# Last tile: w_out and FFN1 whole, on x times g2, with the second norm's squared factor applied to FFN2's result

**Profiler page.** The page is one execution under the profiler, slowest core; times in us unless marked ns, Lnnn a source line. Parts: engine busy times, 40 slices in busy tenths (PEclk is TensorE's granted clock), DMA queues, the critical chain, the costliest instruction groups (busy, mean ns, idle before and its releaser), DMA issues.

```text
span 1085.4 us, 16740 instructions; the slowest of 8 cores (1078.7 to 1085.4 us)
## 1 busy us (share of the span) xinstructions
PE 1014.8 (93%) x5308; PEld 480.5 (44%) x5308; DVE 515.9 (48%) x775; ACT 499.5 (46%) x807; POOL 466.2 (43%) x479
## 2 busy tenths in 40 slices
PE   4898897879999999999999999999999999999997
PEld 1343333334444445444444454444444444474456
DVE  2879997664655414236554143355651432440013
ACT  3888983484545534234455342344554333233211
POOL 1243245346439844215288532062686430426400
PEclk9999999899999999999999999999999999999999
DMA  8899989555969994476467845763777466569632
GB/s 180 240 232 187 196 146 129 105 185 117 193 141 159 164 220 116 175 261 175 101 143 146 181 112 174 249 193 111 154 148 165 117 173 214 118 116 160 164 105 78
DMA packets 25924, 174.78 MB, mean 161 GB/s; under 512 B 2896, under 2 KB 5072, under 8 KB 6992
## 3 DMA queue, kind: packets, MB, share of 16 engines
q0 software_dynamic: 8976, 73.93, 42.2%
q1 hardware_dynamic: 16000, 93.50, 26.2%
q10 hardware_dynamic: 864, 6.29, 1.4%
HBM read 229.28 MB, written 27.26 MB: 236 GB/s over the span
## 4 chain that ended last, share of the span: by engine, by line
PE 73%; DVE 7%; issue 6%; DMA 5%; ACT 5%; POOL 3%; DVEq 0%; ACTq 0%; POOLq 0%; SPq 0%
PE psF L903 19%; PE psF L890 16%; PE psP L726 11%; PE psP L748 8%; PE psF L849 3%; DMA sb_wring<-scr 3%; PE psF L726 3%; PE psX L841 3%; PE psY L841 2%; DVE sb_R L1506 2%; DMA sb_wring<-wblk 2%; ACT L957 1%; PE psS L716 1%; PE psP L882 1%; PE psF L882 1%
## 5 line engine op out<-in xcount | busy, mean ns | idle before, releaser
L890 PE MATMUL psF<-sb_h,sb_wring 128*128 128x512 bf16 x976 | 221.1, 379 | 2.5 <-ACT sb_rl L1226 2.2
L903 PE MATMUL psF<-sb_hid,sb_wring 128*128 128x512 bf16 x928 | 209.6, 379 | 0.0
L1965 POOL TENSOR_TENSOR sb_hid<-sb_rl 128x512 bf16<-128x512 f32 x128 | 137.5, 1078 | 128.3 <-ACT sb_rl L1226 125.5
L726 PE MATMUL psP<-sb_h,sb_wring 128*128 128x512 bf16 x608 | 151.7, 389 | 13.2 <-DVE sb_h L1456 8.9
L748 PE MATMUL psP<-sb_wring,sb_h 128*128 128x512 bf16 x592 | 143.2, 386 | 11.8 <-DMA sb_wring<-scr 7.0
L890 PEld LDWEIGHTS psF<-sb_h,sb_wring 128*128 128x128 bf16 x976 | 95.0, 98 | 118.9 <-issue 5.3
L1226 ACT ACTIVATE sb_rl<-psF 128x512 f32<-128x512 f32 x124 | 73.6, 596 | 140.8 <-PE psF L890 107.9
L903 PEld LDWEIGHTS psF<-sb_hid,sb_wring 128*128 128x128 bf16 x928 | 88.3, 98 | 98.6
L726 PEld LDWEIGHTS psP<-sb_h,sb_wring 128*128 128x128 bf16 x608 | 59.7, 99 | 93.9 <-issue 30.1
L1620 DVE TENSOR_TENSOR sb_x<-psF,sb_x 128x512 f32<-128x512 f32 x53 | 36.5, 689 | 133.2 <-PE psF L903 119.9
L748 PEld LDWEIGHTS psP<-sb_wring,sb_h 128*128 128x128 bf16 x592 | 57.6, 99 | 83.2 <-issue 18.8
(11 more groups left out here) (225 smaller groups left out, 1468.4 us busy)
## 6 DMA issues: line engine op xcount, KB each, us to landing
sb_wring<-scr SPq DMA_DIRECT2D x67, 1024.0 KB, 7.1
sb_wring<-wblk POOLq DMA_DIRECT2D x52, 1024.0 KB, 11.6
scr<-wblk POOLq DMA_DIRECT2D x13, 1024.0 KB, 18.0
sb_x<-xt SPq DMA_DIRECT2D x10, 1024.0 KB, 18.1
outT<-sb_x ACTq DMA_DIRECT2D x6, 1024.0 KB, 6.7
scr<-sb_wring SPq DMA_DIRECT2D x5, 1024.0 KB, 31.1
sb_x<-xt POOLq DMA_DIRECT2D x2, 1280.0 KB, 9.0
sb_x<-xt SPq DMA_DIRECT2D x4, 512.0 KB, 8.2
```

What stands on the lines that cost most here:

```text
L726: ins = pe.matmul(out, lhsT=w3[:, c, cols], rhs=h1(st)[:, c, :], start=(c == 0), stop=(c == 7))
L890: ins = pe.matmul(out, lhsT=w3[:, c, (u % 4) * 128:(u % 4 + 1) * 128], rhs=H[1][:, c, :], start=(c == 0), stop=(c == 7))
L903: ins = pe.matmul(out, lhsT=w3[:, f, :], rhs=hid[:, f, :], start=(f == 0), stop=(f == 31))
L1965: p.tensor_tensor(out=hid[:, u, :], in0=rl[u % 2], in1=rl[u % 2], op=ALU.mult).then_inc(sems["p_hid"], 1)
```

**Starting point.**

| | before |
|---|---|
| median of 3 runs | 1087.5 us (1085.76 to 1087.59) |
| the profiled execution's own time | 1086.92 us |
| span of its slowest core (core 7) | 1085.4 us (cores 1078.7 to 1085.4) |
| TensorE busy, share of span | 1014.8 us, 93% |
| TensorE's granted clock, mean | 0.984 of full speed on that core |
| VectorE / ScalarE / GpSimd busy | 515.9 / 499.5 / 466.2 us |
| last tile's w_out starts | 942.05 us |
| last tile's last FFN2 matmul ends | 1076.95 us |

**Reference program.**

```python
def rmsnorm(x, g):
    y = x * lax.rsqrt(jnp.mean(x * x, axis=-1, keepdims=True) + EPS)
    return y * g

x  = x + m @ w_out                                  # 1024 x 1024
h2 = rmsnorm(x, norm2_g)
x  = x + jnp.square(jax.nn.relu(h2 @ w_ff1)) @ w_ff2  # 1024 -> 4096 -> 1024
return rmsnorm(x, norm_f_g)
```

**Patch.** In the last tile w_out runs as eight units of 512 tokens, as in the other tiles. FFN1's input is x times g2, without the norm's factor, made by VectorE right behind each residual. The squares of the second norm are summed in pairs as in the other tiles; its factor is now 1/(mean + eps) (Exp with -1.0), written by ScalarE behind the second relu. As relu(r a) squared is r squared times relu(a) squared for positive r, FFN2's result is multiplied by that factor on VectorE before it is added to x. All 32 FFN1 units run whole. FFN2 and the final norm keep their halves.

```diff
     for st in range(NST, NALL):
...
-        if not nx:
-            break
         for j in range(8):
             do("wo", st, j)
             if j in (3, 5, 7):
                 do("n2", st, j // 2 - 1)
+        if not nx:
+            break
...
     st = LAST
-    for i in range(16):
-        do("woh", st, i)
-        if i >= 1:
-            do("n2a" if i <= 8 else "n2b", st, (i - 1) % 8)
-    for u in range(SPLIT_U):
-        do("f1a", st, u)
-        if u == 0:
-            do("n2b", st, 7)
     for u in range(32):
         do("f1", st, u)
+        if u in (0, 1):
+            do("n2", st, 3 + u)
...
             def norm(nm, st):
...
-                a.activation(out=rstd[w], in_=rstd[w], func=AF.Exp, scale=-0.5).then_inc(sems["a_rs"], 1)
+                power = -1.0 if (nm, st) == ("n2", LAST) else -0.5
+                a.activation(out=rstd[w], in_=rstd[w], func=AF.Exp, scale=power).then_inc(sems["a_rs"], 1)
...
             def relu(st, u):
                 n = 32 * (st - NST) + u
                 q.wait_ge("pe_f1", n + 1)
+                if st == LAST and u == 0:
+                    q.wait_ge("p_sq", sum_no["n2", LAST, 5] + 1)
...
             def last_ffn():
-                tables(LN)
                 for c in range(8):
-                    square_half("n2a", c)
-                square_half("n2b", 0)
-                norm_half("n2a")
-                for c in range(1, 8):
-                    square_half("n2b", c)
-                norm_half("n2b")
+                    square("n2", LAST, c)
                 for u in range(32):
                     relu(LAST, u)
+                    if u == 1:
+                        norm("n2", LAST)
...
+            def plain_h(c):
+
+                q.wait_ge("pe_f1", 32 * (LAST - NST))
+                q.wait_ge("d_wo", 8 * (LAST - NST) + c + 1)
+                v.tensor_scalar(out=H[1][:, c, :], in0=xT[LAST % 2][:, c, :], scalar1=g2[:, c:c + 1], scalar2=None,
+                                op0=ALU.mult).then_inc(sems["d_h"], 1)
+
+            def scaled_residual(nm, i):
+
+                n = i if nm == "f2" else 5 + i
+                j = i if nm == "f2" else 5 + i % 3
+                cols = slice(0, T) if nm == "f2" else slice(i // 3 * HT, (i // 3 + 1) * HT)
+                width = slice(0, T if nm == "f2" else HT)
+                tmp = rt[0][n % 2][:, width]
+                q.wait_ge("a_rs", norm_no["n2", LAST] + 1)
+                q.wait_ge("pe_f2", 8 * (LAST - NST) + n + 1)
+                v.tensor_tensor(out=tmp, in0=psum((nm, LAST, i))[:, width], in1=rstd[0][:, cols],
+                                op=ALU.mult).then_inc(sems["d_s2"], 1)
+                x = xT[LAST % 2][:, j, cols]
+                q.wait_ge("d_s2", n + 1)
+                v.tensor_tensor(out=x, in0=tmp, in1=x, op=ALU.add).then_inc(sems["d_f2"], 1)
...
             def last_ffn():
-                for i in range(11):
-                    residual_half("woh", i)
-                for c in range(8):
-                    apply_half("n2a", c)
-                    if c < 5:
-                        residual_half("woh", 11 + c)
-                for c in range(8):
-                    apply_half("n2b", c)
+                for j in range(8):
+                    residual("wo", LAST, j)
+                    plain_h(j)
                 for j in range(5):
-                    residual("f2", LAST, j)
+                    scaled_residual("f2", j)
                 for i in range(4):
-                    residual_half("f2h", i)
+                    scaled_residual("f2h", i)
                 for c in range(8):
                     apply_half("nfa", c)
                     if c == 3:
-                        residual_half("f2h", 4)
-                residual_half("f2h", 5)
+                        scaled_residual("f2h", 4)
+                scaled_residual("f2h", 5)
                 for c in range(8):
                     apply_half("nfb", c)
```

More of the change, by code:

```diff
@@ L28 @@
 HT = T // 2
-SPLIT_U = 6
 SOFT = tuple(range(14, 22)) + (22, 24, 26, 28)
@@ L377, in build_nc @@
     pe_walk(lambda kind, st, i: walk.append((kind, st, i)))
-    NORMS = ("n1", "n2", "nf", "n2a", "n2b", "nfa", "nfb")
+    NORMS = ("n1", "n2", "nf", "nfa", "nfb")
     stat_no = {}
@@ L463, in build_nc @@
         elif kind in ("wo", "f1") or kind == "f2" and i % 4 == 0:
-            if kind == "f1" and st == LAST and i < SPLIT_U:
-                continue
             fill(("F", turns["F"] % 2), (kind, st, i if kind != "f2" else i // 4))
             turns["F"] += 1
-        elif kind in ("woh", "f2h") or kind == "f1a" and i < 4:
-            fill((("P", 0), ("F", 0), ("P", 1), ("F", 1))[turns["all"] % 4], ("f1" if kind == "f1a" else kind, st, i))
+        elif kind == "f2h":
+            fill((("P", 0), ("F", 0), ("P", 1), ("F", 1))[turns["all"] % 4], (kind, st, i))
             turns["all"] += 1
-        elif kind == "f1a":
-            fill("XY"[i % 2], ("f1", st, i))
         elif kind == "nfb" and i == 0:
@@ L522, in evicted @@
             return "d_" + nm, 8 * m + i + 1
-        if nm == "woh":
-            return "d_wo", 8 * m + i + 1
         if nm == "f2h":
@@ L530, in build_nc @@
     BLK = {"xa": 0, "ga": 1, "q": 2, "k": 3, "v": 4, "gr": 5, "sa": 6, "sb": 8, "pa": 10, "pb": 10, "wo": 12,
-           "f1": 14, "f2": 22, "woh": 12, "f1a": 14, "f2h": 27}
+           "f1": 14, "f2": 22, "f2h": 27}
     def block_of(kind, st, i):
         tile = max(st, NST)
-        if kind in ("woh", "f1a", "f2h"):
-            return (tile, BLK[kind] + (i % 8 // 4 if kind == "woh" else i // 4 if kind == "f1a" else i % 3))
+        if kind == "f2h":
+            return (tile, BLK[kind] + i % 3)
         return (tile, BLK[kind] + (i // 4 if kind in ("sa", "sb", "pa", "pb", "wo", "f1", "f2") else 0))
@@ L542, in finished @@
             return "pe_" + kind, 8 * m + i + 1
-        if kind == "woh":
-            return "pe_wo", 8 * m + i + 1
         if kind == "f2h":
             return "pe_f2", 8 * m + 5 + i + 1
-        if kind in ("f1", "f1a"):
+        if kind == "f1":
             return "pe_f1", 32 * m + i + 1
@@ L600, in build_nc @@
              + ["d_one", "d_zero", "d_par", "d_h", "d_v", "d_xf", "d_cv", "d_u", "d_sc", "d_hs", "d_flag", "d_r1", "d_rope", "d_gr",
-                "d_qd", "d_sct", "d_kv", "d_st", "d_rd", "d_t2", "d_pa", "d_pb", "d_wo", "d_f2"]
+                "d_qd", "d_sct", "d_kv", "d_st", "d_rd", "d_t2", "d_pa", "d_pb", "d_wo", "d_f2", "d_s2"]
              + ["p_cst", "p_h", "p_sq", "p_xcb", "p_um", "p_hs", "p_ya", "p_rope", "p_kdc", "p_st", "p_yb", "p_m", "p_hid"]
@@ L909, in do @@
                     stat(kind, st, i)
[L910 to L913, removed]
                 elif kind == "f2h":
@@ L993, in square_half @@
                 half, m = int(nm[2] == "b"), LAST - NST
[L994 to L997, removed]
+                q.wait_ge("d_f2", 8 * m + (c + 1 if c < 5 else 5 + 3 * half + c - 4))
                 k = stat_no[nm, LAST, c]
@@ L1004, in norm_half @@
                 half, i = int(nm[2] == "b"), norm_no[nm, LAST]
[L1005 to L1008, removed]
                 tables(LN)
@@ L1638, in apply_half @@
                 x, r = xT[LAST % 2][:, c, cols], rstd[0][:, cols]
[L1639 to L1645, removed]
+                v.scalar_tensor_tensor(out=x, in0=x, scalar=gf[:, c:c + 1], in1=r, op0=ALU.mult,
+                                       op1=ALU.mult).then_inc(sems["d_xf"], 1)
             def prefix(st):
@@ L1961, in hidden @@
                 if u == 0:
-                    q.wait_ge("pe_wo", 8 * (st - NST) + (8 if st < LAST else 16))
+                    q.wait_ge("pe_wo", 8 * (st - NST) + 8)
                     q.wait_ge("p_m", 8 * (st - NST) + 8)
@@ L2030, in merge @@
                         square_sum("n1", st + 1, (1, 3, 5)[(2, 4, 5).index(j)])
[L2031 to L2034, removed]
                 square_sum("n2", st, 1)
```

**Forecast.** TensorE was taken to bound the last tile: w_out's release to FFN1's seventh unit falls from 30.4 to 24.2 us, gaining 6.2 us, less 0.5 us in the tail. Net 5.7 us gives 1081.8 us, between 1079.8 and 1084.5.

**After the run.** The edit saved 0.54% of the run time.

The kernel takes 1081.28 us (median) against 1087.5 us before, a ratio of 0.9946 with a 95% interval of 0.9934 to 0.9959, that is 4.5 to 7.2 us saved. One of the five runs took 1179.52 us, with the cores of one die at a granted clock of 0.87 to 0.89; like such runs of the experiments it is left out of the ratio. The profiled execution took 1082.27 us; the span of its slowest core (core 3) is 1080.5 us.

The account below looks back on a forecast made before the run.

Parts of the forecast that it names:

- What bounds: Last tile: TensorE bounds it, the chain running through its matmuls from w_out to the last FFN2 unit, with short detours.
- The stretch: From w_out's release to FFN1's seventh unit: 24.2 us with whole units instead of 30.4, a gain of 6.2 us.
- The last residual and its product with g2: End of w_out: both are covered by FFN1's first seven matmuls, 1.5 us.
- The norm between the second and third relu: ScalarE in FFN1: table load 1.28 us, Ln and Exp about 0.6 each, mostly covered by two PSUM banks; 0.5 us added.
- The tail: After FFN2's last matmul: the added half product costs 0.43 us, with its hand-over about 0.5 us.
- five added products that hide under FFN2: FFN2: of the products added ahead of every residual, five hide under the next units; the last lies in the tail.
- Weights coming late: FFN1: weight blocks needed 6 us earlier come late and cancel the 6.2 us gain, about 1090.5 us; slower 0.02.
- The sum: Whole kernel: 6.2 us gained on the path less 0.5 us in the tail, net 5.7 us, to 1081.8 us.

**Why the prediction was right.**

The main cause of the saving: in the kernel before, TensorE waited in nearly every half unit of w_out for the residual, the square and the mean of the half before (4.9 us of waits from w_out's release to the seventh unit of FFN1, where that kernel began to run FFN1 whole, most of them in w_out), and with the change's whole units it waits 0.5 us. Three runs show it. With the mean matmuls alone placed one half unit later, and nothing else changed, the kernel took 1084.99 us against 1087.72 us, and TensorE came to FFN1's seventh unit 3.6 us earlier. With the deferred factor and FFN1 whole, but w_out still in halves, it took 1088.78 us, no different from before. With whole units alone, the factor applied ahead of FFN1, it took 1090.76 us, slower than before. So the deferral gains little by itself: its worth is that w_out and FFN1 may run whole without TensorE standing still for the norm.

Point by point:

- **What bounds.** The prediction took TensorE's way from w_out to FFN2 for the path. That held: FFN2 lasts 57.0 us in both kernels, and all of the gain stands ahead of it.
- **The stretch.** From w_out's release to FFN1's seventh unit 24.2 us were predicted, 24.3 us came, against 30.4 us before. The prediction took the old 30.4 us as one lump and called the detours through residual, square and norm short. That reading was off, though the sum did not hang on it: taken apart, the stretch held 23.7 us of units (0.11 + 27 x 0.873), 1.8 us of means (16 x 0.11) and 4.9 us of waits, by far the largest part of what could be saved. The new one holds 22.7 us of units (0.22 + 13 x 1.727), 1.1 us of means (5 x 0.21) and 0.5 us of waits. So of the 6.1 us, 4.4 us are waits, 0.7 us means, and 1.0 us units; 0.75 us of the last is that seven whole instead of seven half matmuls run ahead of the release. Of the waits the kernel with only its means placed later saved 3.6 us; most of what it kept is the first FFN1 half unit, which there still took 2.1 us for 0.87 us of work.
- **The last residual and its product with g2** were to hide behind FFN1's first seven matmuls. They do: w_out's last residual takes 0.69 us, its product 0.49 us, and FFN1's first unit runs in 1.73 us from 958.30 to 960.03 us.
- **The norm between the second and third relu** was put at 0.5 us of waiting. ScalarE's timeline with the change, and the row of TensorE that waited for it:

```profile
962.07 0.60 ACT L1179 ACTIVATE sb_rl<-psF 128x512 f32<-128x512 f32 x1 [1.29 <-PE psF L851]
962.69 1.28 ACT L914 ACT_TABLE_LOAD   x1
963.98 0.69 ACT L980 ACTIVATE sb_rstd<-psS,sb_small 128x512 f32<-128x512 f32 x1
964.76 0.63 ACT L983 ACTIVATE sb_rstd<-sb_rstd 128x512 f32<-128x512 f32 x1
965.30 1.10 ACT L1179 ACTIVATE sb_rl<-psF 128x512 f32<-128x512 f32 x2
```

```profile
966.02 6.20 PE L851 MATMUL psF<-sb_h,sb_wring 128*128 128x512 bf16 x28 [0.38 <-ACT sb_rl L1179]
```

  Table load, Ln and Exp take the 2.6 us ahead of the third relu, and the two PSUM banks that whole FFN1 units take in turn leave 0.38 us of waiting to TensorE, once, on the fifth unit. The table load begins 0.02 us behind the relu and Ln 0.01 us behind the load. The Trainium skill ("ScalarE: Activation LUTs", "What ACT_TABLE_LOAD costs") gives 1283 ns for the load, as here, and a drain of about 1380 ns with it; no such drain shows in these rows, and the measurement decides.
- **The tail**, with the added product ahead of its last residual, was put at 0.5 us more and measures 0.53 us more (3.15 against 2.62 us from FFN2's last matmul to the first final product). The prediction counted five added products that hide under FFN2; there are eleven in all, five whole and six by halves, so ten hide, and they cost nothing: FFN2 lasts as long as before.
- **Weights coming late**, the way to a slower kernel, did not happen. This group of the last tile (kernel after; busy, mean ns, then idle before) has no other wait than the relu's, and the pace is the old one too (224 matmuls in 48.51 us, against a timeline row of 208 in 45.06 us before: 3.45 us for 16 more):

```profile
L851 PE MATMUL psF<-sb_h,sb_wring 128*128 128x512 bf16 x256 | 55.9, 379 | 0.4 <-ACT sb_rl L1179 0.4
```

- **The sum.** A net gain of 5.7 us was predicted, to 1081.8 us. The traces show 5.5 us from the release to the end, the times 6.2 us (4.5 to 7.2) and 1081.28 us; the difference between the two is within the interval.

Not tried was the deferral with halves and later means together, so how far the kernel comes without whole units is open.

**What to carry to other kernels.**

A unit split in halves to hide a dependent chain hides it only if the half is longer than the hand-over, or if its result is asked for a unit later; here 0.87 us of work stood against 1.1 us of residual, square and mean, and of the 4.9 us of waits the timeline printed only 1.6 us as idle time; the rest is found by the distance between starts. A factor that commutes with the layer (here through relu and square) can be moved behind it, and its gain is to be looked for in the scheduling that it allows: each half of this change was worth nothing or less by itself. Before taking up such algebra, move the small dependent matmuls one unit later; that alone brought 2.0 to 4.0 us here.

**What the runs showed of the hardware.**

With whole units and the factor ahead of FFN1 (1090.76 us), the wait cost more than its own length. The busy time by stretch in that run (slowest core; length, TensorE busy and matmuls, granted clock, DMA share, GB/s):

```profile
959.00:962.00 3.00, 1.21 (x5) 1.00 1.02 156
962.00:964.00 2.00, 0.00 (x0) 0.69 1.03 152
964.00:966.00 2.00, 1.75 (x3) 0.50 0.97 184
966.00:968.00 2.00, 1.75 (x3) 0.50 1.04 217
968.00:970.00 2.00, 1.87 (x5) 0.50 0.60 123
970.00:972.00 2.00, 2.00 (x6) 0.50 0.00 0
972.00:974.00 2.00, 2.00 (x8) 0.75 0.00 0
974.00:978.00 4.00, 4.00 (x21) 1.00 0.00 0
```

TensorE had waited 1.29 us and, behind a single mean matmul, 2.58 us; its granted clock then fell from full (2.4 GHz) to half (1.2 GHz) and was whole again only after 972 us. The chain of waits of that core has FFN1 behind its first seven matmuls, and FFN2's first row:

```profile
968.72 56.01 PE psF L851 x249
1024.73 10.36 PE psF L864 x48
```

These 249 FFN1 matmuls took 56.01 us on this core, and 54.6 to 56.0 us on the cores whose trace has them in one piece, where 249 at the pace of FFN1 in the kernel before (44.89 us for 208) take 53.7 us: the half clock cost 0.9 to 2.3 us. The Trainium skill ("TensorE: Matmul & The Clock Gate", "What's actually happening") says that the clock is gated to 1.2 GHz by how busy the engine has been; the trace agrees. In the kernels before and after, the clock stays at 1.00 on all eight cores from 935 to 1000 us, so it has no part in the difference of that stretch.
